# bf16 copies of the weights in DRAM, the first norm during the previous attention, and parameters in three marks, in a two-layer hybrid trunk

### What does this kernel compute?

```python
h = rms_norm(x, norm1_w[i])
pa, pb, pc, pd = split(h @ w_in[i])              # 1024 -> 2564 columns
ya = gmlp_mixer(pa, ...)                         # gelu, norm, causal 128x128 gate
yb = ssd_mixer(pb, ...)                          # conv of 4, silu, chunked state scan, norm
yc = pool_mixer(pc, ...)                         # trailing means of 2, 4, 8, 16
yd = diff_attn_mixer(pd, ...)                    # 4 heads x 2 components, causal, ALiBi
x = x + concat([ya, yb, yc, yd]) @ w_out[i]
h = rms_norm(x, norm2_w[i])
x = x + (silu(h @ w_gate[i]) * (h @ w_up[i])) @ w_down[i]     # 1024 -> 2816 -> 1024
```

### Which lines change?

It has five parts.

1. Weight copies. GpSimd casts the weights from float32 in slabs 0 and 4 alone. SyncE then stores each piece as bf16 into DRAM (`wm_d`, `wf_d`), and in the layer's three later slabs loads it from there. A slot of a ring is free for a new piece only when its store has landed.
2. First norm ahead. x of slab p is loaded into the scratch of gating and state (`xn`), once these are done with slab p-1. Its squares and their sum are made by GpSimd (15 operations; in slab 0 ScalarE squares), one matmul with ones sums over partitions, and it is a step behind the attention of slab p-1 (`first`), or after two pieces of the output projection where slab p-1 is a layer's first. The second norm squares all eight tiles on ScalarE in float32, adds on GpSimd, sums by one matmul, and is placed among the projections of slab p+1.
3. Parameters in three marks. `p_conv` (convolution and zeroed states; needs the column parameters), `p_head` (attention and decay) and `p_gate` (gating matrix and biases) stand in for `p_ready`. The column parameters are sent right behind x, the gating matrix behind the weight piece 'a' in place of 'b2'.
4. In the last slab, the SwiGLU uses all eight PSUM banks in turn in place of banks 6 and 7.
5. Stores and loads of x are streams of their own on SyncE, and the dry run's durations of DMA are other ones, so the merged order changes on every engine.

```diff
 def mix_count(k):
+    slot = range(k % NMIX, k + 1, NMIX)
+    if cast_mix(k):
+        return 'mw%d' % (k % NMIX), sum(32 if i % 8 == 0 else 16 for i in slot if cast_mix(i))
+    return 'mh%d' % (k % NMIX), 16 * len(slot)
...
+def first_in_att(p):
+    return p < NP and (p - 1) % 4 > 0
 def att_steps(p):
...
     while late:
         values()
+    if first_in_att(p + 1):
+        out.append(('first', None, None, None, 2 * (k % 2)))
+        k += 1
...
 DryGpSimd.dma_start:
-        return self.took(0.95, free(in_) * int(in_.ap[0][1]) * 4 / 300e3)
+        return self.took(0.95, free(out) * int(out.ap[0][1]) * 6.6e-6)
 DrySync.dma_start:
-        return self.took(0.1, free(in_) * int(in_.ap[0][1]) * 4 / 300e3)
+        return self.took(0.75, free(in_) * int(in_.ap[0][1]) * (4 if in_.dtype == F32 else 2) * 3.3e-6)
...
+    wm_d = nc.dram_tensor("wmix", [2, 8, 128, 4096], BF16, kind="Internal").ap()
+    wf_d = nc.dram_tensor("wffn", [2, NPIECE, 128, 4096], BF16, kind="Internal").ap()
...
 tensor, trunk:
-            def norm(n):
...
-                for c in range(8):
...
-                    pe.matmul(ps[:, b, :], onesb[:], sq[c % 4], start=c == 0, stop=c == 7).then_inc(s['nmm'], 1)
+            def first(p, b):
+                pe.wait_ge(s['n1_acc'], 15 * p + 15)
...
+                pe.matmul(ps[:, b, :], onesb[:], sqb1).then_inc(s['n1_mm'], 1)
+            def second(p):
+                yield
+                b = take(p + 1, 'n2')
+                pe.wait_ge(s['n2_acc'], 7 * p + 7)
+                pe.matmul(ps[:, b, :], onesb[:], sqb2).then_inc(s['n2_mm'], 1)
...
                 for t in range(4):
+                    if p and t == 2:
+                        yield from second(p - 1)
...
 tensor, state:
                     if cb == 0 and p % 4 == 0:
-                        pe.wait_ge(s['p_ready'], p // 4 + 1)
+                        pe.wait_ge(s['p_conv'], p // 4 + 1)
 tensor, gating:
                     if t == 0 and p % 4 == 0:
-                        pe.wait_ge(s['p_ready'], p // 4 + 1)
+                        pe.wait_ge(s['p_gate'], p // 4 + 1)
...
 scalar:
+                        if p and n == UNIT0[p][0]:
+                            act.wait_ge(s['h2'], 8 * p)
...
 gpsimd, loads:
-            for p in range(NP):
+            for p in (0, 4):
...
-                    if p % 4 == 0 and name == 'b2':
+                    if name == 'a':
...
 gpsimd, hidden_loads:
+                if not cast_ffn(f):
+                    continue
...
 gpsimd, first (p > 0):
+                    pool.tensor_tensor(xacc if c == 0 else xsq, xnc(c), xnc(c), ALU.mult).then_inc(s['n1_acc'], 1)
+                    if c:
...
+                        pool.tensor_tensor(sqb1 if c == 7 else xacc, xacc, xsq, ALU.add).then_inc(s['n1_acc'], 1)
...
 sync, hidden (mixing is alike):
+                if cast_ffn(f):
+                    landed(sp, s, *ffn_count(f))
+                    sp.dma_start(out=kept, in_=fw[:, slot, 0:n]).then_inc(s['fh%d' % slot], 16)
+                else:
+                    first = f - NPIECE * (p % 4)
+                    piece_used(sp, s, f - NRING)
+                    landed(sp, s, *ffn_kept(first))
+                    sp.dma_start(out=fw[:, slot, 0:n], in_=kept).then_inc(s['fh%d' % slot], 16)
```

More of the change, by code:

```diff
@@ L475, in build @@
     qrs = [q.alloc([512], F32) for _ in range(2)]
+    nsq = [q.alloc([512], F32) for _ in range(2)]
+    nacc = q.alloc([512], F32)
+    sqb2 = q.alloc([512], BF16)
+    rs2 = nacc
+    sqb1 = tq[:].bitcast(BF16)
     ta = sb("ta", [128, 8 * KB], U8)
@@ L571, in trunk @@
                 S = p % 4
-                yield from norm(2 * p)
+                if p == 0:
+                    yield
+                    first(0, 5)
+                    gone[5] = 'n1_ln', 1
                 slot, k = mix_use(p, 'v')
@@ L640, in trunk @@
                         m.then_inc(s['av'], 1)
+                    elif kind == 'first':
+                        if done[b]:
+                            pe.wait_ge(s[done[b][0]], done[b][1])
+                        first(p + 1, b)
+                        done[b] = 'n1_ln', p + 2
                     else:
@@ L658, in trunk @@
                     if c % 4 == 0:
-                        pe.wait_ge(s['mw%d' % slot], mix_count(k))
+                        landed(pe, s, *mix_count(k))
                     if c == 0:
@@ L663, in trunk @@
                     gone[b] = 'wo_add', 8 * p + c + 1
-                yield from norm(2 * p + 1)
+                    if c == 1 and p + 1 < NP and not first_in_att(p + 1):
+                        yield
+                        b = take(p, 'n1')
+                        first(p + 1, b)
+                        gone[b] = 'n1_ln', p + 2
+            yield from second(NP - 1)
         def state(pe):
@@ L888, in trunk @@
         def trunk(act):
[L889 to L907, removed]
             yield
@@ L948, in trunk, with first @@
                         if S == 0 and pr == 0:
-                            act.wait_ge(s['p_ready'], p // 4 + 1)
+                            act.wait_ge(s['p_head'], p // 4 + 1)
                         act.activation(mixT[:, 6 + pr, :], ps[:, b, 0:256].bitcast(BF16), AF.Identity, scale=subc).then_inc(s['mix_d'], 1)
-                yield from norm(p, 2 * p + 1)
+        def first(act):
+            yield
+            for p in range(NP):
+                if p == 0:
+                    for c in range(8):
+                        yield
+                        if c % 2 == 0:
+                            act.wait_ge(s['x_in%d' % (c // 2)], 16)
+                        if c > 1:
+                            act.wait_ge(s['n1_acc'], max(1, c - 2))
+                        act.activation(yg[c % 2], xnc(c), AF.Square).then_inc(s['n1_sq'], 1)
+                yield
+                act.wait_ge(s['n1_mm'], p + 1)
+                if p:
+                    act.wait_ge(s['h1'], 8 * p)
+                if p == 0:
+                    bank = 5
+                elif first_in_att(p):
+                    bank = [b for kind, hd, u, n, b in ATT[p - 1] if kind == 'first'][0]
+                else:
+                    bank = tr_bank(p - 1, 'n1')
+                act.activation(rs1, ps[:, bank, :], AF.Ln, scale=1.0 / D, bias=EPS).then_inc(s['n1_ln'], 1)
+                yield
+                act.wait_ge(s['n1_ln'], p + 1)
+                act.activation(rs1, rs1, AF.Exp, scale=-0.5).then_inc(s['n1_rs'], 1)
@@ new lines, in second @@
+        def second(act):
+            yield
+            for p in range(NP):
+                for c in range(8):
+                    yield
+                    act.wait_ge(s['wo_add'], 8 * p + c + 1)
+                    if c > 1:
+                        act.wait_ge(s['n2_acc'], 7 * p + max(1, c - 2))
+                    elif p:
+                        act.wait_ge(s['n2_acc'], 7 * p)
+                    act.activation(nsq[c % 2], xT[p % 2][:, c, :], AF.Square).then_inc(s['n2_sq'], 1)
+                yield
+                act.wait_ge(s['n2_mm'], p + 1)
+                if p:
+                    act.wait_ge(s['h2'], 8 * p)
+                act.activation(rs2, ps[:, tr_bank(p + 1, 'n2'), :], AF.Ln, scale=1.0 / D, bias=EPS).then_inc(s['n2_ln'], 1)
+                yield
+                act.wait_ge(s['n2_ln'], p + 1)
+                act.activation(rs2, rs2, AF.Exp, scale=-0.5).then_inc(s['n2_rs'], 1)
@@ L1181, in norm, with first @@
+        def first(dve):
+            yield
+            for p in range(NP):
                 for c in range(8):
@@ L1594, in trunk, with first, second @@
                         pool.tensor_tensor(fl(ob), fl(oo), ssb[:].unsqueeze(2).to_broadcast([128, 8, 64]), ALU.mult).then_inc(s['ob'], 1)
-                yield from norm(p, 2 * p + 1)
+        def first(pool):
+            yield
+            for p in range(NP):
+                n = 15 * p
+                if p == 0:
+                    for c in range(1, 8):
+                        yield
+                        pool.wait_ge(s['n1_sq'], c + 1)
+                        if c > 1:
+                            pool.wait_ge(s['n1_acc'], c - 1)
+                        left = nacc if c > 1 else yg[0]
+                        out = sqb1 if c == 7 else nacc
+                        pool.tensor_tensor(out, left, yg[c % 2], ALU.add).then_inc(s['n1_acc'], 1 if c < 7 else 9)
+                    continue
+                for c in range(8):
+                    yield
+                    if c % 2 == 0:
+                        pool.wait_ge(s['x_in%d' % (c // 2)], 16 * (p + 1))
+                    if c > 1:
+                        pool.wait_ge(s['n1_acc'], n + 2 * c - 1)
+                    pool.tensor_tensor(xacc if c == 0 else xsq, xnc(c), xnc(c), ALU.mult).then_inc(s['n1_acc'], 1)
+                    if c:
+                        yield
+                        pool.wait_ge(s['n1_acc'], n + 2 * c)
+                        if c == 7:
+                            pool.wait_ge(s['n1_mm'], p)
```

(12 more changed lines are left out.)

391 lines of the change are left out of this document (227 added, 164 removed).

### What did one profiled run look like?

The page is one execution under the profiler, slowest core; times in us unless marked ns, Lnnn a source line. Parts: engine busy times, 40 slices in busy tenths (PEclk is TensorE's granted clock), DMA queues, the critical chain, the costliest instruction groups (busy, mean ns, idle before and its releaser), DMA issues.

```text
span 2288.6 us, 32211 instructions; the slowest of 8 cores (2256.2 to 2288.6 us)
## 1 busy us (share of the span) xinstructions
PE 1838.7 (80%) x10164; PEld 831.6 (36%) x10164; DVE 943.1 (41%) x1787; ACT 788.8 (34%) x1192; POOL 728.2 (32%) x952
## 2 busy tenths in 40 slices
PE   2364898887978699897797978796998888879898
PEld 0121343433433344343342324333443433334343
DVE  2252564233652356133365426624561324712333
ACT  1133334511327234751235213352347312474000
POOL 1254343411533344221154313533442213522110
PEclk9675899798988799679898999896996899957999
DMA  7833399298488359539848793986594595712887
GB/s 129 113 47 65 56 129 151 50 177 136 68 120 187 55 72 140 103 52 163 132 57 144 136 179 44 136 161 119 81 139 95 87 177 86 108 46 33 145 128 137
DMA packets 226466, 250.73 MB, mean 110 GB/s; under 512 B 14832, under 2 KB 179200, under 8 KB 226304
## 3 DMA queue, kind: packets, MB, share of 16 engines
q0 software_dynamic: 199856, 197.68, 59.4%
q1 hardware_dynamic: 26448, 50.99, 7.0%
HBM read 429.54 MB, written 16.78 MB: 195 GB/s over the span
## 4 chain that ended last, share of the span: by engine, by line
PE 55%; DMA 16%; DVE 10%; issue 7%; POOL 6%; ACT 5%; DVEq 0%; SPq 0%; ACTq 0%; POOLq 0%
PE ps L535 33%; PE ps L878 10%; DMA s_fw<-ffn_w_up 8%; PE ps L621 4%; PE ps L638 4%; DMA s_mw<-w_in 4%; DVE s_h L1195 4%; ACT s_tr L943 2%; DMA s_wsTm<-gm_wsT 2%; DMA s_fw<-ffn_w_down 2%; PE ps L711 1%; DVE s_ta L1416 1%; POOL s_tr L1556 1%; DMA s_rowp<-rowp 1%; POOL s_tr L1577 1%
## 5 line engine op out<-in xcount | busy, mean ns | idle before, releaser
L535 PE MATMUL ps<-s_h,s_fw 128*128 128x512 bf16 x2816 | 686.1, 396 | 98.4 <-DMA s_fw<-ffn_w_up 53.0
L535 PEld LDWEIGHTS ps<-s_h,s_fw 128*128 128x128 bf16 x2816 | 271.9, 101 | 462.8 <-issue 199.7
L878 PE MATMUL ps<-s_act,s_fw 128*128 128x512 bf16 x1408 | 332.9, 384 | 18.9 <-DVE s_x L1465 12.5
L943 ACT ACTIVATE s_tr<-ps,s_cF 128x1024 bf16<-128x1024 f32 (+3 forms) x334 | 284.1, 889 | 67.7 <-PE ps L621 63.3
L1069 ACT ACTIVATE s_sg<-ps 128x512 f32<-128x512 f32 x176 | 105.0, 596 | 494.1 <-PE ps L535 491.0
L535 PE MATMUL ps<-s_h,s_mw 128*128 128x512 bf16 x896 | 227.0, 401 | 14.8 <-DMA s_mw<-w_in 8.7
L1454 DVE SCALAR_TENSOR_TENSOR s_sg<-s_sg,ps 128x512 f32<-128x512 f32 x176 | 120.6, 685 | 269.6 <-ACT s_sg L1069 269.0
L878 PEld LDWEIGHTS ps<-s_act,s_fw 128*128 128x128 bf16 x1408 | 133.3, 99 | 177.2 <-issue 39.2
L638 PE MATMUL ps<-s_v,s_tr 128*128 128x65 bf16 x1976 | 155.0, 231 | 31.1 <-POOL s_tr L1577 16.4
L1460 DVE SCALAR_TENSOR_TENSOR s_act<-s_sg,ps 128x512 bf16<-128x512 f32 x176 | 120.9, 687 | 126.9 <-PE ps L535 122.9
L535 PE MATMUL ps<-s_mw,s_h 128*128 128x512 bf16 (+1 forms) x512 | 108.2, 356 | 72.3 <-DVE s_h L1195 69.1
(11 more groups left out here) (172 smaller groups left out, 1983.5 us busy)
## 6 DMA issues: line engine op xcount, KB each, us to landing
s_mw<-w_in POOLq DMA_DIRECT2D x32, 1024.0 KB, 11.0
s_fw<-ffn_w_gate POOLq DMA_DIRECT2D x32, 1024.0 KB, 12.8
s_fw<-ffn_w_up POOLq DMA_DIRECT2D x32, 1024.0 KB, 20.0
s_fw<-ffn_w_down POOLq DMA_DIRECT2D x32, 1024.0 KB, 13.8
s_mw<-w_out POOLq DMA_DIRECT2D x16, 1024.0 KB, 18.0
s_fw<-ffn_w_gate POOLq DMA_DIRECT2D x16, 768.0 KB, 24.6
s_fw<-ffn_w_up POOLq DMA_DIRECT2D x16, 768.0 KB, 12.0
s_fw<-ffn_w_down POOLq DMA_DIRECT2D x16, 768.0 KB, 12.0
```

Source lines behind the costliest of these rows:

```text
L535: m = pe.matmul(out, lhs(k), rhs(k), start=k == 0, stop=k == 7)
L878: mm = pe.matmul(ps[:, b, :], wd[:, j0 + j - a, c * 128:c * 128 + 128], actr[:, j, :], start=j == 0, stop=j == n - 1)
L943: act.activation(PT[n % NPT][:, :, c0:c1], ps[:, b:b + 2, c0:c1], AF.Exp, bias=cF[:, ali:ali + 1]).then_inc(s['exp'], 1)
```

### How fast was the old version?

| | |
|---|---|
| time, median of 2 runs | 2286.22 us |
| profiled execution: its own time, its span | 2290.2 us, 2288.6 us |
| spans of the 8 cores | 2256.2 to 2288.6 us |
| granted TensorE clock, by core | 0.859 to 0.865 |
| busy: PE, DVE, ACT, POOL | 1838.7, 943.1, 788.8, 728.2 us |
| share of the span: PE, DVE, ACT, POOL | 80, 41, 34, 32% |
| DMA | 226466 packets, 250.73 MB, mean 110 GB/s |
| DRAM read, written | 429.54 MB, 16.78 MB |
| TensorE's share of the chain of waits | 55% |

### Faster or slower?

The kernel now needs 5.9% less time.

The changed kernel took 2150.12 us (median of 2 runs, 2139.72 and 2160.53) against 2286.22 us before. The ratio is 0.9405, interval 0.9209 to 0.9601. Timed again on another occasion with more runs it took 2149.57 us (2143.67 to 2151.96), a ratio of 0.9367, interval 0.933 to 0.9403. All eight cores are shorter: 2098.8 to 2138.2 us in the profiled execution.

What follows compares the result with a forecast made beforehand. TensorE was taken to bound the kernel, though waiting about a fifth of the span. Gains at start, slab borders, weights and end made 115 us, less 5 us for GpSimd: 2176 us from 2286, between 2125 and 2240.

Steps and rivals of the forecast that it cites:

- start: Start of slab 0: shorter TensorE waits for the first normalised slab (15 us) and the gating matmuls (25 us), 40 us.
- slab borders: Between slabs: first norm done during attention, projections run while the second is made; 30 us of 42.2 us of waits.
- weights: Weight loads: three quarters of bytes change queue; 53.0 us of up-weight waits nearly vanish in six slabs of eight, 40 us.
- end: Last slab: with all banks, a few of the 32.4 us of waits for the gate product go, 5 us.
- 5 given back by GpSimd: Attention: GpSimd's serial squares and sums stand in front of masks, an estimated loss of 5 us.
- The 15 us for the first normalised slab: Kernel start: column parameters sent right behind x take 15 us off a wait of up to 33.7 us.
- The 32.0 us for the single mark: Kernel start: gating matmuls' wait for one mark behind all parameters; matrix sent four weight pieces earlier, 25 us gained.

### Why was the prediction nearly right in its total, and wrong in its terms?

The forecast was faster, 2176 us, between 2125 and 2240; measured were 2150 us, 136 us less than before where 110 were forecast. The direction and the range held. The sum was built from five terms: start 40 us, slab borders 30, weights 40, end 5, and 5 given back by GpSimd. The start failed, the borders were twice too large, the weights too small beside the rest of the change, the end is within what was forecast, and the last was not isolated. Two parts of the gain, TensorE's own matmuls and the merged order, were not in the sum at all.

**What carried the time.** No single part did. The largest that one edit takes away is the weight copies: with all weights cast again in every slab the changed kernel took 2203 to 2211 us in place of 2150, 54 to 62 us more, and TensorE waited 161.4 us for weights in place of 84.1. But they carry that only beside the rest of the change: in the kernel before, copies and the dry run's new durations of DMA together took off 15 to 18 us (ratio 0.993), where the new durations alone took off 30. The other half, about 80 us, is there without the copies: TensorE waits 30.7 us for its norms in place of 111.1, the ones matmuls fell from 128 to 16, and the merged order is another one.

**What the sum was made of.** Every term of the forecast was a wait of TensorE. Of the 141 us by which the profiled span fell (mean of six cores, 2266.8 to 2125.9), 76 are idle time (435.7 to 359.9) and 65 are busy time (1831.1 to 1766.0). About 28 us of the busy time are the 112 matmuls that are gone; the other 37 are the matmuls that stayed, taking less time at a higher granted clock (0.862 before, 0.875 after). For both the forecast had no term.

**Weights, forecast 40 us, as the waits for up weights vanish.** Those waits did vanish (53.0 to 5.5 us), by the mechanism given: a piece of 1 MB lands in 6.5 us as a copy and in 14 to 16 us when cast. The step that failed is that this wait would be the copies' worth. The waits for mixing weights were 8.7 us in the kernel before; with everything in the change but the copies they are 132.4 us, with the copies 65.6. About half of that growth needs no other part of the change than the order: the kernel before with the new durations alone waits 64.9 us for them, its norms still at the border. A part is a wait hidden behind another: with both norms moved back to the border, the changed kernel waits 38.3 us for mixing weights in place of 65.6. The term was too small by 15 to 20 us in the changed kernel. In the kernel before, over the new durations, the copies gained nothing at all and cost 17 us, about 14 of them in slab 0.

**Slab borders, forecast 30 us.** The wait went as forecast: from 42.2 us behind the first slab to 1.5. With both norms put back between output projection and the next projections the changed kernel took 2163 us, so their place is worth 13 to 15 us, half of the term (the intervals of the two ratios just touch). And it is not worth that as a wait: the wait for the norms came back by 24 us, other waits shrank by as much, and TensorE's idle time stayed at 364 us. Its busy time rose by 18 us, at a granted clock of 0.860 in place of 0.875.

**Start, forecast 40 us.** This step failed: slab 0's output projection ended at the same time as before (last addition starts at 236.8 us before, at 235.4 us after). The 15 us for the first normalised slab came and were lost again: the first projection started at 29.8 us in place of 48.5, 19 us earlier, but then TensorE waited 8.2 us for the third weight piece, which now went out behind the gating matrix, and 4.9 us for the fourth, and GpSimd's squares and sums stood among the last masks of slab 0's attention. Without the stores of the copies slab 0 was 10 us shorter.

The 32.0 us for the single mark went to nothing, but not by what the forecast named. It had the gating matrix sent four weight pieces earlier; it is two (behind the second piece in place of the fourth). With one mark in place of three and the matrix back behind the fourth piece, the gating matmuls waited only 4.1 us. What had held the matrix in the kernel before was most likely five SwiGLU pieces that GpSimd sent right in front of it (at 55.3 us, the matrix at 60.9 us, 38.8 us to land); in the changed kernel those pieces wait for the last mixing piece and go out from 149.7 us on, and with the single mark the matrix landed in 9.7 us. No run puts that one wait back.

The same run, one mark and the later matrix, was 15.6 us shorter in slab 0, and the whole kernel took 2135 us: the part of the change that was forecast to give 25 us costs 10 to 15. Why is open between the place of that transfer and the merged order, which changed with it.

**GpSimd's squares, forecast to cost 5 us.** No run isolates them. GpSimd's row shows them between masks up to 205 us in slab 0, and there TensorE's wait for masks rose from 13.7 to 23.5 us. Over the whole span it rose from 16.4 to 44.4 us, but the wait for GpSimd's last step of each head fell from 47.6 to 23.0, so the sum of the two is nearly the same, and the size of the term stays open.

**End, forecast 5 us.** With the two old banks the changed kernel took 2147 and 2154 us: between nothing and a few us. The term is neither borne out nor refuted.

**What was missing.** First, TensorE's own work. Summing the squares outside of TensorE takes 112 matmuls away; the diff said so, and they were not costed. With each norm's matmul issued eight times and the order held, the time went from 2150 to 2162 us, 13 to 17 us, about half of the 28 to 31 us by which the busy time rose. Second, the merged order. Changing only the two durations of DMA in the dry run of the kernel before took it from 2286 to 2256 us, and changing them back in the changed kernel took it to 2165 us. The forecast treated the order as neutral, but it is worth 16 to 30 us, as much as most terms of the sum. Every edit but the eight matmuls shifts it too, so each single worth of 15 us carries a doubt of that size.

Copies 58, place of the norms 14, matmuls 15, order 18 and three marks in place of one -12 are together 93 of some 140 us. They are not strictly to be added, since each was taken from the whole and the order moved with most of them. The rest isn't isolated. It may lie in the norm's other half (before, the ones matmuls of a norm waited 35.2 us for squares, one by one; now 19.9 us, in slab 0 alone), in the loads of x into their own buffer, in the later SwiGLU pieces, and in parts that pay only together, as the copies do; no run settles that. That the forecast came near is in part luck: the terms that were too large (start, borders, by about 55 us) nearly made up for those too small or missing.

### What carries over to other kernels?

A wait in the profile is what is left after all other waits have hidden theirs, so the worth of removing two of them is not the sum. Here the wait for the norms came back by 24 us with the norms at the border, that for mixing weights shrank by 27, and idle time stayed the same. Where a host program orders the instructions, run the kernel before with the new order alone as the first experiment, for an order can be worth more than the change: the copies looked like a gain of 15 us until that run showed 30 without them. And split a gain into TensorE's busy and idle time before reading any wait: here 65 of 141 us were busy time, matmuls that were gone and a higher granted clock.

### What did the runs show of the hardware?

TensorE was granted its two levels in other shares by order alone. With the same matmuls the mean granted clock went from 0.859 to 0.865 on all cores before to 0.869 to 0.888 with the new order, and the time fell by 30 us although the waits for weights got longer (122.7 us against 68.4). On the six cores with complete records the busy time of the same 10164 matmuls fell by 38 us (1831.1 to 1793.4) and the idle time by 12. In the changed kernel, with the old durations put back, the busy time rose by 24 us (1766.0 to 1789.8), the idle time hardly (359.9 and 362.1), and the granted clock was 0.865 in place of 0.875. So what the order moves is for the most part the clock that is granted; what in the order moves it, no run shows. At a mean of 0.859 TensorE is at 1.2 GHz, the lower level, for 28% of 2288.6 us (twice 1 less 0.859), 645 us; at 0.873, the changed kernel's slowest core, for 25% of 2138.2 us, 543 us. In the kernel before, the stretch of attention from 1740 to 1800 us was granted 0.57 and the SwiGLU stretch after it 1.00 (time busy and count of matmuls, weight loads, then the other engines, clock, DMA share, GB/s):

```profile
1740.00:1800.00 60.00, 50.21 (x389) 24.99 (x388) 11.57 (x24) 39.00 (x43) 19.78 (x25) 0.57 0.06 10
1800.00:1860.00 60.00, 55.36 (x253) 24.05 (x251) 23.82 (x36) 9.75 (x14) 11.34 (x12) 1.00 0.92 165
```

Stores of freshly cast pieces cost 10 to 14 us in the first slab that stores them: 49 MB more were moved in all, slab 0 of the changed kernel was 10 us longer than without the copies, and in the kernel before it was 14 us longer with the copies than with the new durations alone. The other slab that stores, slab 4, was not looked at.
